# Feed-forward up chunks with both halves of the stream as one 512-column operand

### Which function is being tuned?

```
for l in range(2):
    h = h + hybrid_mixer(rms_norm(h, norm_mix_g[l]), ...)          # projections, conv, pooling, mLSTM
    h = h + memory_cross_attention(rms_norm(h, norm_xattn_g[l]), mem_n, ...)
    hn = rms_norm(h, norm_ffn_g[l])
    if l == 0:  h = h + (silu(hn @ w1) * (hn @ w3)) @ w2            # dense, D_FF = 2816
    else:       h = h + moe_swiglu(hn, ...)                         # top 2 of 8 experts
return rms_norm(h, final_norm_g)
```

### What was edited?

The dense stage alone is edited.

- `b_hi` and `b_lo` become the two halves of one tile `b_pair`, so that block k of both can be one moving operand of 2 x 256 = 512 columns (two pieces, 8 KB apart).
- A step (k, n) of an up chunk becomes two matmuls: the high part of the weights by high and low part of the stream at once, 512 columns wide, and the low part of the weights by the high part of the stream, 256 columns wide, into the first half of the bank. The three products of before are the same three.
- Each half n has now a bank of its own, `ps[2 * i + n]`, in which columns 0 to 255 and 256 to 511 have still to be added. Two `tensor_reduce` on DVE do this for each up chunk (`halves`), reading a bank as pairs that lie 256 columns apart, and write to `z_sig` (i = 0) or `sgb` (i = 1). Their signal `ff_read` frees the banks; the multiplication by the factor reads SBUF.
- All four banks are used in every group. PE's up chunk of group g waits for the reduces of group g - 1 (for g = 0, for the residual additions in front of the stage).
- The reduces of up(0,0) stand ahead of the loop. The reciprocal moves from the end of `mixer(0)` into `scaled(0)`, behind the low part of chunk 3. In `gated`, the reduces stand ahead of the wait for silu.
- The parameter transposes into bank 3 near the end of the stage wait for `ff_read` in place of `ff_mul`.

```diff
-        b_hi, b_lo = sb("b_hi", [P, KB, T], F32R), sb("b_lo", [P, KB, T], F32R)
+        b_pair = sb("b_pair", [P, 2, KB, T], F32R)
+        b_hi, b_lo = (b_pair[:, i, :, :] for i in range(2))
...
@@ DVE, end of mixer(0)
                     ahead(layer, SPL - 1)
-                    dve.wait_ge(std_done.sem, std_done.at(0, 3))
-                    ch.link(dve.reciprocal(rstd[:, 1, :], rstd[:, 0, :]))
@@ DVE, dense
+                def halves(dst, i):
+                    for n in range(2):
+                        ins = dve.tensor_reduce(dst[:, n, :], ps[2 * i + n][:, :].rearrange("p (a t) -> p t a", a=2), AX, ALU.add)
+                    ins.then_inc(ff_read.sem, 1)
...
                 def scaled(g):
                     multiplied(layer, N_MIX + FF_SEQ.index(("up", g, 0)))
                     if g >= 2:
                         dve.wait_ge(ff_lo.sem, ff_lo.at(layer, g - 1))
                     z = z_sig[:, 2 * (g % 2):2 * (g % 2) + 2, :]
-                    dve.tensor_tensor(z, ps[(2 * g) % 4][:, :].rearrange("p (a t) -> p a t", a=2), each, ALU.mult).then_inc(ff_pre.sem, 1)
+                    if g:
+                        halves(z, 0)
+                    dve.wait_ge(ff_read.sem, ff_read.at(layer, 2 * g + 1))
+                    if g == 0:
+                        dve.wait_ge(std_done.sem, std_done.at(0, 3))
+                        ch.link(dve.reciprocal(rstd[:, 1, :], rstd[:, 0, :]))
+                    dve.tensor_tensor(z, z, each, ALU.mult).then_inc(ff_pre.sem, 1)
...
                 def gated(g):
-                    dve.wait_ge(ff_silu.sem, ff_silu.at(layer, g + 1))
                     multiplied(layer, N_MIX + FF_SEQ.index(("up", g, 1)))
                     s, d = 2 * (g % 2), 2 * (g % 4)
                     z = z_sig[:, s:s + 2, :]
-                    ch.link(dve.tensor_tensor(z, z, ps[(2 * g + 1) % 4][:, :].rearrange("p (a t) -> p a t", a=2), ALU.mult))
+                    halves(sgb, 1)
+                    dve.wait_ge(ff_read.sem, ff_read.at(layer, 2 * g + 2))
+                    dve.wait_ge(ff_silu.sem, ff_silu.at(layer, g + 1))
+                    ch.link(dve.tensor_tensor(z, z, sgb[:, :, :], ALU.mult))
                     dve.tensor_tensor(z, z, each, ALU.mult).then_inc(ff_mul.sem, 1)
...
+                multiplied(layer, N_MIX)
+                halves(z_sig[:, 0:2, :], 0)
                 for c in range(SPL, N_FF + SPL):
@@ PE, dense
-                        if g >= 2:
-                            s = (ff_pre, ff_mul)[i]
-                            pe.wait_ge(s.sem, s.at(layer, g - 1))
+                        if g:
+                            pe.wait_ge(ff_read.sem, ff_read.at(layer, 2 * (g - 1) + i + 1))
+                        else:
+                            pe.wait_ge(h_att.sem, h_att.at(layer, 2 * i + 2))
                         wh, wl = weights(c, KB)
-                        b = ps[(2 * g + i) % 4]
...
-                                cols = slice(n * P, (n + 1) * P)
-                                ins = three(b[:, n * HALF:(n + 1) * HALF], wh[:, k, cols], wl[:, k, cols], b_hi[:, k, :], b_lo[:, k, :],
-                                            k == 0 and n == 0, k == KB - 1)
+                                cols, b = slice(n * P, (n + 1) * P), ps[2 * i + n]
+                                pe.matmul(b[:, :].rearrange("p (a t) -> p a t", a=2), wh[:, k, cols], b_pair[:, :, k, :], start=(k == 0), stop=False,
+                                          skip_group_check=True)
+                                ins = pe.matmul(b[:, 0:T], wl[:, k, cols], b_hi[:, k, :], start=False, stop=(k == KB - 1), skip_group_check=True)
...
                     if j == N_FF - 2:
-                        pe.wait_ge(ff_mul.sem, ff_mul.at(0, N_FFG - 1))
+                        pe.wait_ge(ff_read.sem, ff_read.at(0, 2 * N_FFG))
                         params(1, 3)
```

More of the change, by code:

```diff
@@ L399, in trunk @@
         ff_pre = sig("ff_scaled", 0, N_FFG)
+        ff_read = sig("ff_banks_read", 0, 2 * N_FFG)
         ff_silu = sig("ff_silu", 0, N_FFG)
```

### Where does the old version spend its time?

How to read it: one execution, slowest core, us unless ns; L and a number is a source line. 1 busy time by engine, 2 the same in 40 slices (tenths; PEclk the granted TensorE clock), 3 DMA queues, 4 the chain that set the end, 5 groups by cost and what they waited for, 6 DMA issues and landing times.

```text
span 2035.9 us, 33445 instructions
## 1 busy us (share of the span) xinstructions
PE 2010.7 (99%) x12871; PEld 1830.6 (90%) x12871; DVE 1640.0 (81%) x1672; ACT 1304.4 (64%) x1168; POOL 9.2 (0%) x65
## 2 busy tenths in 40 slices
PE   8999999999999999999999999999999999999997
PEld 8999999999999999999988888888888888888886
DVE  5998967565558988776588888988889888898887
ACT  7666555453346566554567777777777777777776
POOL 0000000000000000000000000000000000000000
PEclk9999999999999999999999999999999999999999
DMA  7545545455555545564389899999999989999895
GB/s 243 186 130 187 167 165 187 145 181 189 184 166 166 184 133 167 189 195 156 134 315 380 323 370 365 339 376 325 370 344 359 376 324 374 335 356 384 321 380 186
DMA packets 309915, 527.22 MB, mean 259 GB/s; under 512 B 13598, under 2 KB 156598, under 8 KB 309814
## 3 DMA queue, kind: packets, MB, share of 16 engines
q1 hardware_dynamic: 309814, 525.81, 73.8%
HBM read 524.73 MB, written 1.05 MB: 258 GB/s over the span
## 4 chain that ended last, share of the span: by engine, by line
PE 83%; DVE 9%; ACT 4%; issue 4%; DMA 0%; DVEq 0%; SPq 0%; POOL 0%; ACTq 0%
PE ps L1699 25%; PE ps L1701 25%; PE ps L1700 25%; DVE w_lo L1092 4%; ACT w_hi L690 1%; DVE c L1159 1%; PE ps L2073 1%; ACT w_hi L697 1%; PE ps L2148 1%; PE ps L1852 1%; PE ps L1872 1%; PE ps L1818 0%; DMA raw<-in_w_in 0%; PE ps L2137 0%; PE ps L2136 0%
## 5 line engine op out<-in xcount | busy, mean ns | idle before, releaser
L1092 DVE TENSOR_TENSOR w_lo<-raw,w_hi 128x2048 fp32r<-128x2048 f32 (+1 forms) x330 | 752.1, 2280 | 228.9 <-ACT w_hi L690 163.9
L1699 PE MATMUL ps<-w_hi,a_hi 128*128 128x512 f32 (+1 forms) x1472 | 565.9, 384 | 0.0
L1701 PE MATMUL ps<-w_hi,a_lo 128*128 128x512 f32 (+1 forms) x1472 | 560.5, 381 | 0.0
L1700 PE MATMUL ps<-w_lo,a_hi 128*128 128x512 f32 (+1 forms) x1472 | 559.6, 380 | 0.0
L1699 PE MATMUL ps<-a_hi,w_hi 128*128 128x256 f32 x1456 | 416.3, 286 | 3.8 <-DVE w_lo L1092 2.4
L1700 PE MATMUL ps<-a_lo,w_hi 128*128 128x256 f32 x1456 | 411.9, 283 | 0.0
L1701 PE MATMUL ps<-a_hi,w_lo 128*128 128x256 f32 x1456 | 411.9, 283 | 0.0
L697 ACT ACTIVATE w_hi<-raw 128x2048 fp32r<-128x2048 f32 x171 | 328.1, 1919 | 122.3 <-PE ps L1701 122.3
L690 ACT ACTIVATE w_hi<-raw 128x2048 fp32r<-128x2048 f32 (+1 forms) x159 | 300.5, 1895 | 88.5 <-PE ps L1701 84.6
L1701 PEld LDWEIGHTS ps<-w_hi,a_lo 128*128 128x128 f32 x1472 | 276.5, 188 | 53.7
L1700 PEld LDWEIGHTS ps<-w_lo,a_hi 128*128 128x128 f32 x1472 | 276.8, 188 | 50.7
(11 more groups left out here) (320 smaller groups left out, 2127.0 us busy)
## 6 DMA issues: line engine op xcount, KB each, us to landing
raw<-in_moe_w SPq DMA_DIRECT2D x171, 1024.0 KB, 6.0
raw<-in_w_in SPq DMA_DIRECT2D x68, 1024.0 KB, 5.2
mem_t<-in_moe_w SPq DMA_DIRECT2D x56, 1024.0 KB, 5.5
area<-in_moe_w SPq DMA_DIRECT2D x56, 1024.0 KB, 5.5
xf<-in_moe_w SPq DMA_DIRECT2D x56, 1024.0 KB, 5.3
raw<-in_ffn_w SPq DMA_DIRECT2D x33, 1024.0 KB, 5.2
raw<-in_w_mlstm_out SPq DMA_DIRECT2D x8, 1024.0 KB, 5.0
raw<-in_w_out SPq DMA_DIRECT2D x8, 1024.0 KB, 5.8
```

What stands on the lines that cost most here:

```text
L1092: return dve.tensor_tensor(dst, whole, as_f32(hi), ALU.subtract)
L1699: pe.matmul(dst, wh, xh, start=start, stop=False, skip_group_check=True)
L1700: pe.matmul(dst, wh, xl, start=False, stop=False, skip_group_check=True)
L1701: return pe.matmul(dst, wl, xh, start=False, stop=stop, skip_group_check=True)
```

### What were the times without the change?

| | us |
|---|---|
| median of 3 runs (lowest, highest) | 2037.68 (2036.8, 2040.47) |
| profiled execution, its time | 2037.62 |
| profiled execution, its span | 2035.9 |
| PE busy in the span | 2010.7 |
| DVE busy | 1640.0 |
| ACT busy | 1304.4 |

### What did the forecast say?

PE was taken to bound the kernel: -4.69 + 0.1 (matmuls) + 0.75 + 5.06 (start waits) + 0.8 (clock) = +2.0 us, time 2039.6. The forecast's own range was 2037.3 to 2041.6, the wide range 2036.3 to 2044.2.

### Did it help?

About level: a run takes 0.20% more time than it did.

| | before | after |
|---|---|---|
| median, us (9 runs each) | 2037.89 | 2042.30 |
| lowest to highest, us | 2036.80 to 2040.47 | 2041.09 to 2043.97 |
| span of the profiled execution, us | 2035.9 | 2039.5 |
| ratio, with its 95% interval | | 1.0020 [1.0011, 1.0029] |

The change costs 4.4 us where +2 was forecast. That is inside the range on record and just above 2041.8, where the prediction let slower begin. The interval lies wholly above 1.

A forecast was written before the change was run, and what follows sets the result against it.

The forecast's parts named there:

- C: Rival: up-chunk steps of mixed widths keep 0.360 us, so nothing is saved; +6.3 us, 2043.9; chance 0.09.
- A: Rival: DVE's reduces are slow, slowing the kernel; +21 us (2058.7) at r = 1.14, +6 (2043.7) at 0.80; chance 0.14.
- Matmuls: PE's 22 up chunks: a step falls from 0.360 to 0.3467 us, 4.69 us less, with 0.1 lost in the first chunk.
- The reduces: DVE: 44 new reduces at 0.61 us start to start, the second of a pair ending at 0.61 + 0.69; 27 us in all.
- The chain: ACT and DVE's work per group takes 16.44 us against PE's 16.85, so it fits by 0.41 us and stays hidden.
- The waits at the start: PE waits for the new reduces 0.75 us at up(1,0) and 5.06 us at up(1,1).
- The end: Last down chunk, down(10), covered by 1.3 us; DVE's later residual additions cost nothing.
- The clock: PE's wait of 5 us may lower the granted clock for a while; 0.8 us taken between bounds 0 and 1.7.
- B: Rival: no PE wait at the stage's start; -4.6 us, 2033.0; chance 0.04.
- D: Rival: the stall stands but mixed widths gain another 4.7 us, no extra behind a 512-column matmul; 2035; chance 0.05.

The follow-up runs named there:

- e4: The changed kernel with the 256-column matmul of each up-chunk step left out; 2039.62 us (one run) against 2038.20 for the kernel before.
- e2: e1 with the reduces of up(0,0) and the reciprocal also moved ahead of the low part of chunk 2; 2033.89 us against 2038.20 before.
- e1: The changed kernel with the reduces of up(0,1) moved ahead of the low part of chunk 4; 2037.81 us against 2038.20 for the kernel before.
- e7: e2 with each 512-column matmul cut into two of 256; 2037.76 us against 2037.82 for the kernel before.
- e5: e2 with, for each k, both wide matmuls and then both narrow ones; 2033.52 us against 2037.82 for the kernel before.
- e3: The changed kernel with the stream's high and low part of a block laid out contiguously; 2043.06 us against 2038.20 for the kernel before.
- e9: e2 with one extra 128 x 128 matmul ahead of each up(g,0) from g = 2 on; 2036.27 us (one run) against 2039.13.
- e6: e2 with the narrow matmul of each step ahead of the wide one; 2036.76 us (one run).
- e8: e5 with an up chunk's 16 wide matmuls first and its 16 narrow ones behind; 2034.65 us against 2037.82 for the kernel before.

### Why was the prediction right and where it was wrong?

**The direction and the mechanism** were right. PE set the end, DVE's order made a wait at up(1,1), and it outweighed the matmuls. The size was not: 4.4 us is more than twice the forecast, 2042.3 lies above the forecast's own range of 2037.3 to 2041.6, and only the wide range, made to hold C and the mild half of A, has it. Step by step, by the prediction's own parts:

1. **Matmuls: the mis-sized term.** "I take 4.7, because the extra is the same 0.0133 at both widths"; it was 2.73. The price of the wide matmul (0.2274 in e4) and of the narrow one were right singly, and 0.3467 was right for three and a half chunks. Their alternation ran at 0.3533 in the first half of up(0,0), which made that chunk lose 0.13 instead of 0.1, and in the other eighteen (e2 without any wait confirms -2.56 for the stage). The bound of 0 to 4.7 held it; the choice of one end did not. It is the larger part of the error: +1.96.
2. **The reduces** measured 0.683 us each (a pair 1.28), forecast 0.69. Two operands 1 KB apart in PSUM are read as fast as contiguous ones (0.691 for 512 of them).
3. **The chain** fits beside PE: 16.43 us (e4) against 16.44. What PE takes for a group is 11.31 + 5.76 = 17.07, not 16.85, which leaves 0.64 instead of 0.41 beside the chain; ACT waits for PE for 0.9 us a group (8.1 us in 9 waits). No wait of PE stands in any later group.
4. **The waits at the start** were 0.59 and 4.96, forecast 0.75 and 5.06. The stage began 1.34 us earlier in this execution (414.02 for 415.36); corrected for that, silu was forecast at 431.03 and stood at 431.13. That "the place in the program order makes the wait" is shown by e1 and e2: the same instructions elsewhere, and it is gone. No run left the reduces in their place and made them free, so the wait of 2.7 us that should then remain is argued, not shown. The step missed what e1 found, that the lateness is met at the down chunk once the wait is taken away.
5. **The end** was covered, as said.
6. **The clock** cost 1.42, where the middle of 0 and 1.7 was taken: +0.62.

The errors, +1.96 and +0.03 for the matmuls, +0.62, -0.16 and -0.10 for the two waits, and 0.12 that the balance leaves over, add up to 2.47: +4.49 in the stage for the forecast +2.02.

**The rivals.** A (slow reduce) fell with the 0.683 us. The Trainium skill, "Advanced Engine Details and Errata", section "PSUM Cachelines", warns of patterns that are not contiguous; it names matmuls as what they slow down, so it spoke for A less than the prediction has it, and this reduce shows no such cost. The Trainium skill, "VectorE: DVE Perf Modes", section "Mode 1× (REGULAR) — the baseline", says that strides and PSUM operands are taken as they come, and the trace agrees. B (no wait) fell, but its condition, reduces ahead of the low part of chunk 4, is e1. Its price of 2033.0 was not reached there (2037.8): it has the matmuls at their full 4.69, and leaves out the first wait, which stayed, and the down chunks. e2, which has no wait, is the run that B describes: 2033.9, 2.56 us off the stage for B's 4.6. C named the right kind of effect (a mixed step is dearer than its parts) at twice its size: 0.360 was forecast, 0.3533 came. D fell. The right answer lay between the forecast and C, and the chances treated them as either-or.

The Trainium skill's 2.5 ns of fixed cost for a matmul ("TensorE: Matmul & The Clock Gate", section "Wait — 56ns, not 53.3ns?") would make the edit worth 0.9 us; e7 against e2 and e5 measures 2.6 and 3.9. The rows were the better guide, though not exact.

### What carries over to other kernels?

When work is added to a helper engine, first write down that engine's program order around the place where buffers come back after one chunk only, and put the instruction that frees a bank ahead of everything that waits for a third engine: here the same instructions made the stage 4.5 us longer in one order and 2.6 us shorter in another (medians: 4.4 slower, 4.3 faster). Taking a wait away can lay bare the next one on the same chain, so move the whole late chain, not its last link. And a price per instruction taken from a stream of one width is only a bound for a stream that mixes widths; where the order is free, grouping equal widths is worth a try: e5 took 1.35 us off the stage, which its median can't confirm.

### What did the runs show of the hardware that was not expected?

- An alternating stream of 512- and 256-column matmuls, each with its own weights, has two paces, 0.3467 and 0.3533 us a step, with no instruction changed between them (after: three and a half chunks and the rest; e3: group 2; e9: alternating groups). It is not the seam of the operand (e3), not the wide form alone (e4), not the order within the step (e6). Behind 256-column matmuls that start an even 0.120 us apart it is the slow one, behind uneven ones the fast one (60 entries, no exception). Grouping brings 0.3484 (e5) and 0.3478 (e8). Why it has two paces stays open.
- PE idle for 4.96 us with dense work on both sides brought the granted clock from 1.00 to 0.88 and 0.50, and it stayed at 0.50 for some 3 us of full work: 1.42 us on top of the wait. Waits of 0.6 (after), 0.7 (e1) and 1.1 us (e8) cost no clock. Gaps of 2.64 us in e4 did in one place (0.50 behind 524.80) and not in another (1.00 behind 508.36).
- 44 reduces of 0.68 us, 28 us of DVE in all, and the moved reciprocal fit beside a PE that is busy all the time without a trace in the stage's length (e7: 191.13 for 191.12).
